# Reordering the first stage of an mLSTM block with adaptive norm: transfers, roots, modulation sums and one pair of small matmuls

**Trace summary.** The page is one execution under the profiler, slowest core; times in us unless marked ns, Lnnn a source line. Parts: engine busy times, 40 slices in busy tenths (PEclk is TensorE's granted clock), DMA queues, the critical chain, the costliest instruction groups (busy, mean ns, idle before and its releaser), DMA issues.

```text
span 1087.3 us, 14704 instructions
## 1 busy us (share of the span) xinstructions
PE 1072.2 (99%) x5139; PEld 901.3 (83%) x5139; DVE 728.5 (67%) x1289; ACT 447.4 (41%) x824; POOL 167.8 (15%) x149
## 2 busy tenths in 40 slices
PE   6999999999999999999999999999999999999997
PEld 6888888888888888888888888888888888888886
DVE  6846777477478627888666676756667465844666
ACT  7852232322234216754343333334333325444435
POOL 3752221212326423310000000000000000000000
PEclk9999999999999999999999999999999999999999
DMA  9425453532543423115536435453643879665544
GB/s 377 171 78 170 127 189 97 150 126 59 169 126 91 165 75 136 59 43 200 187 114 214 154 124 177 154 177 116 211 158 113 304 269 396 216 193 193 194 155 156
DMA packets 88091, 178.94 MB, mean 165 GB/s; under 512 B 8377, under 2 KB 31545, under 8 KB 86993
## 3 DMA queue, kind: packets, MB, share of 16 engines
q1 hardware_dynamic: 87104, 176.63, 48.3%
q0 software_dynamic: 480, 1.09, 0.3%
q10 hardware_dynamic: 432, 0.27, 0.1%
HBM read 135.97 MB, written 40.16 MB: 162 GB/s over the span
## 4 chain that ended last, share of the span: by engine, by line
PE 98%; DVE 1%; DMA 0%; ACT 0%; issue 0%; DVEq 0%
PE OP L2388 27%; PE OP L2088 21%; PE O L2388 15%; PE ST L2388 6%; PE DC L2388 5%; PE AD L2388 5%; PE O L2088 3%; PE ST L2088 3%; PE AD L2088 2%; PE DC L2088 2%; PE O L2245 1%; PE O L2261 1%; PE DC L2261 1%; PE ST L2136 1%; PE ST L2228 1%; PE OP L2162 1%
## 5 line engine op out<-in xcount | busy, mean ns | idle before, releaser
L1853 DVE TENSOR_TENSOR dL<-dF,dH 128x1024 fp32r<-128x1024 f32 x77 | 93.0, 1223 | 69.8 <-ACT dH L1235 69.1
L2088 PE MATMUL OP<-wH,hH 128*128 128x512 f32 (+1 forms) x360 | 135.0, 375 | 0.1
L2088 PE MATMUL OP<-wH,hL 128*128 128x512 f32 (+1 forms) x360 | 132.0, 367 | 0.0
L2088 PE MATMUL OP<-wL,hH 128*128 128x512 f32 (+1 forms) x360 | 131.7, 366 | 0.0
L1235 ACT CAST dH<-dF 128x1024 fp32r<-128x1024 f32 x77 | 79.8, 1051 | 89.1 <-DMA dF<-w_units 37.8
L2388 PE MATMUL OP<-tH,wsH 128*128 128x512 f32 x264 | 102.7, 389 | 0.0
L2388 PE MATMUL OP<-tL,wsH 128*128 128x512 f32 x264 | 102.7, 389 | 0.0
L2388 PE MATMUL OP<-tH,wsL 128*128 128x512 f32 x264 | 102.7, 389 | 0.0
L2088 PEld LDWEIGHTS OP<-wH,hL 128*128 128x128 f32 x360 | 67.8, 188 | 11.3
L2088 PEld LDWEIGHTS OP<-wH,hH 128*128 128x128 f32 x360 | 67.9, 189 | 10.3 <-issue 0.3
L2088 PEld LDWEIGHTS OP<-wL,hH 128*128 128x128 f32 x360 | 68.0, 189 | 10.0
(11 more groups left out here) (344 smaller groups left out, 2642.2 us busy)
## 6 DMA issues: line engine op xcount, KB each, us to landing
raw<-w_units SPq DMA_DIRECT2D x76, 512.0 KB, 4.8
dF<-act_mid SPq DMA_DIRECT2D x77, 256.0 KB, 2.9
ada<-ada_rest SPq DMA_DIRECT2D x64, 256.0 KB, 2.9
wst<-w_units SPq DMA_DIRECT2D x44, 256.0 KB, 4.9
down_mid<-wst SPq DMA_DIRECT2D x22, 512.0 KB, 3.2
dF<-down_mid SPq DMA_DIRECT2D x44, 256.0 KB, 2.9
dF<-w_units SPq DMA_DIRECT2D x33, 256.0 KB, 5.6
ada<-ada_first SPq DMA_DIRECT2D x8, 1024.0 KB, 10.1
```

The lines of the kernel that those rows point to most:

```text
L1853: nc.vector.tensor_tensor(dL[g][:], dF[g][:], dH[g][:].bitcast(F32), ALU.subtract).then_inc(d_L, 1)
L2088: ins = nc.tensor.matmul(out_ap, lhs[a], rhs[b], start=(n == 0 and i == 0), stop=(last and i == 2))
```

**Timings so far.**

- median of 3 runs: 1089.62 us (1089.36 to 1090.15)
- profiled execution: 1089.08 us, span 1087.3 us
- PE busy: 1072.2 us, 99% of the span
- DVE / ACT / POOL busy: 67% / 41% / 15%
- share of PE in the chain that ended last: 98%
- granted TensorE clock: 0.999

**Computes.**

```python
c_act = jax.nn.silu(c)
mod = c_act @ ada_w[layer] + ada_b[layer]
sh1, sc1, g1, sh2, sc2, g2 = [m[:, None, :] for m in jnp.split(mod, 6, axis=-1)]
h = rms_norm(x) * (1.0 + sc1) + sh1
y = mlstm_mixer(h, w_in, b_if, norm_w, w_out)   # q, k, v, o, gates = split(h @ w_in)
x = x + g1 * y
h = rms_norm(x) * (1.0 + sc2) + sh2
x = x + g2 * swiglu(h, w_gate_up, w_down)
return rms_norm(x) * final_norm_w
```

**Patch.**

- c is loaded first on SyncE's queue; before, ScalarE issued it on its own queue, ahead of b1.
- The order of the loads on SyncE's queue becomes: c, x 0 to 2, modulation weights 0, x 3 to 7, the first half of the first projection weights (raw), the gates' weights, modulation weights 1, 2, the second half of raw, modulation weights 3 and so on. Before, modulation weights 1 and the gates' weights went ahead of x 7 and raw.
- ScalarE takes the root of tile t before it evacuates the transposes of tile t-2.
- VectorE makes the sum of block 1 after the last diagonal, in three pieces around the evacuations of tiles 6 and 7; before, pieces of it followed diagonals 5, 6 and 7.
- GpSimd splits raw before the gates' weights.
- TensorE issues the `mod_columns` of block 1 inside block 0, after the six q and k matmuls of its second half; before, it stood ahead of block 0. The wait for the split gates' weights moves behind the q and k matmuls of block 0's first half.

```diff
--- before.py
+++ after.py
@@ -465,17 +465,16 @@
                     sp.wait_ge(acc0_ok, N1 * (k - 3))
                 sp.dma_start(ada0[:, k % 4], ada_first[k]).then_inc(ada0_in[k % 4], 16)
 
+            sp.dma_start(craw[:], c_col).then_inc(c_in, 16)
             for t in range(NT):
                 sp.dma_start(xin[:, t, :], x[t]).then_inc(x_in[t], 16)
                 if t == 2:
                     ada_first_tile(0)
-                if t == 6:
-                    ada_first_tile(1)
-                    sp.dma_start(wg_raw[:], w_gates).then_inc(wg_in, 16)
             load_unit(0, (0,))
-            for k in range(2, KD):
+            sp.dma_start(wg_raw[:], w_gates).then_inc(wg_in, 16)
+            for k in range(1, KD):
                 ada_first_tile(k)
-                if k == 3:
+                if k == 2:
                     load_unit(0, (1,))
                 if k == 6:
                     load_unit(1, (0,))
@@ -729,15 +728,15 @@
                 nc.gpsimd.tensor_tensor(cols_of(hL, k, half), cols_of(xnT, k, half), cols_of(hH, k, half).bitcast(F32),
                                         ALU.subtract).then_inc(m_L, 1)
 
+            first_high()
+            for c in range(4):
+                first_low(c)
             pool.wait_ge(wg_in, 16)
             pool.wait_ge(wg_zero, 1)
             wgH, wgL = (gate_weights[:, :, c:c + GATE_ROWS] for c in (0, 64))
             nc.gpsimd.tensor_copy(wgH, wg_raw[:]).then_inc(wg_H, 1)
             pool.wait_ge(wg_H, 1)
             nc.gpsimd.tensor_tensor(wgL, wg_raw[:], wgH.bitcast(F32), ALU.subtract).then_inc(wg_L, 1)
-            first_high()
-            for c in range(4):
-                first_low(c)
             for k in range(KD):
                 for half in range(2):
                     low1(k, half)
@@ -905,7 +904,6 @@
                         act.wait_ge(*free)
                     nc.scalar.copy(piece(wH[:, slot(k), :], i), piece(raw, i)).then_inc(w_H, 1)
 
-            act.dma_start(craw[:], c_col).then_inc(c_in, 16)
             act.dma_start(b1[:], ada_first_b).then_inc(b1_in, 16)
             act.wait_ge(c_in, 16)
             nc.scalar.activation(cact[:], craw[:], ACT.Silu).then_inc(c_act, 1)
@@ -952,9 +950,9 @@
                 if t:
                     act.wait_ge(n_ms, t)
                 square(t, xin[:, t, :])
+                root(t)
                 if t >= 2:
                     evac_xT(t - 2)
-                root(t)
             act.wait_ge(b1_ok, 1)
             mod_columns(0)
             modulate(0, 0)
@@ -1436,11 +1434,11 @@
                     evac_xT(t - 2)
                 if 1 <= t <= 3:
                     sum1(0, 3 * (t - 1), min(3 * t, KD))
-                if t >= 5:
-                    sum1(1, 2 * (t - 5), 2 * (t - 4))
+            sum1(1, 0, 3)
+            evac_xT(NT - 2)
+            sum1(1, 3, 6)
+            evac_xT(NT - 1)
             sum1(1, 6)
-            evac_xT(NT - 2)
-            evac_xT(NT - 1)
             for k in range(2, KD):
                 sum1(k)
             dve.wait_ge(bif_in, 32)
@@ -2139,8 +2137,6 @@
                         ins.then_inc(n_tr, 1)
                     if t == 4:
                         mod_columns(0)
-                mod_columns(1)
-                pe.wait_ge(wg_L, 1)
                 ws = unit_weights(0, 2 * DK)
                 for k in range(KD):
                     if k % 4 == 0:
@@ -2158,6 +2154,10 @@
                                         hs, k, k, last)
                             if last:
                                 ins.then_inc(qk_mm, 1)
+                        if k == 0 and half == 0:
+                            pe.wait_ge(wg_L, 1)
+                        if k == 0 and half == 1:
+                            mod_columns(1)
                         for i in range(2):
                             ins = nc.tensor.matmul(OP[half][:], gate_weights[:, k, :], hs[i], start=(k == 0 and i == 0),
                                                    stop=(last and i == 1))
```

**After the run.** Change in run time: +0.30%.

The kernel after the change took 1092.22 us (median of 7 runs, 1091.85 to 1094.16), the kernel before, run beside it, 1089.36 us (7 runs, 1088.02 to 1090.15): a ratio of 1.0030, 95% interval 1.0020 to 1.0039, that is 2.9 us slower. The profiled span grew from 1087.3 to 1090.5 us, TensorE's busy time from 1072.2 to 1074.2 us, though the program has the same 5139 matmuls: some of them ran slower.

The account below looks back on a forecast made before the run. TensorE was taken to set the end, so only time ahead of its first work and holes until block 2 count: -1.2 + 2.7 + 0.3 = +1.8 us, less some 0.3, gives +1.5 us, 1091.1 us, range 1089.2 to 1092.6 us.

Parts of the forecast that it names:

- The earlier start: Ahead of TensorE's first transposes: c lands 1 to 1.5 us sooner, x 0 becomes the limit, stage starts 1.2 us earlier.
- The chain behind the moved matmuls: From block 1's matmuls against ones over ScalarE and GpSimd to block 1: 3.95 us, starting block 1 2.7 us later.
- 0.3 us less for the matmuls no longer ahead of block 0: Ahead of block 0: removing block 1's matmuls against ones from there takes some 0.3 us off the sum.
- 0.3 us more at block 2: At block 2: pieces of ScalarE and GpSimd stand behind one another, a further loss of 0.3 us.
- the strongest way to the other side: Whole start moves over 3 us, first transposes at 1.8 us a tile, not 3.5: about 1088.4 us; chance of faster 0.07.

**Why the prediction was wrong about the outcome.**

The main cause of the 2.9 us is the place of two small matmuls, those that add block 1's modulation sum over the partitions, behind the six q and k matmuls of block 0's second half. With this placement alone in the kernel before, the time rose by 4.5 us. It costs twice: block 1 waits for a chain of 3.85 us over ScalarE and GpSimd that now starts late, and in the idle time TensorE's granted clock fell from 1.00 to 0.50 for about the first eight matmuls of block 1. The prediction had the first cost and not the second: it forecast 1.5 us more, within 0.2%.

- **The earlier start** was forecast at 1.2 us, by c landing sooner and x 0 as the next limit. Right: c took 1.8 us from issue to its use and not 4.0 us, ScalarE then waited for x 0, and the transposes started at 7.09 us instead of 8.62 us, 1.5 us earlier. The second tile's transposes took 2.62 us instead of 2.18 us, so 1.10 us were left from the third tile on.
- **The chain behind the moved matmuls** was forecast at 3.95 us, with TensorE standing idle ahead of block 1. Right: 28.55 to 32.40 us, 3.85 us. (The prediction's own rows, 30.37 to 32.93 us and 1.3 us for the low part, add up to 3.86 us and not 3.95 us.) From the start of block 0's second half to block 1 it took 5.34 us instead of 2.66 us, 2.7 us more; less the gain of 1.1 us, that is the 1.56 us by which block 1 started late.
- **0.3 us less for the matmuls no longer ahead of block 0** was wrong. Block 0's first half did start earlier, but its second half waited for the low part of h (0.71 us idle ahead of 27.06 us), as the prediction itself said, and the moved matmuls stand behind the second half. With the placement alone in the kernel before, that half started only 0.1 us earlier.
- **0.3 us more at block 2**, for ScalarE and GpSimd standing behind one another, did not come: block 2 followed its matmuls against ones without a wait. Slow matmuls did not hide it, for with the waits filled and the clock at 1.00 block 2 started 4.14 us after block 1, where the kernel before took 4.10 us. The two small errors cancel, which is luck.
- **The step that failed is what was left out of the sum: the clock.** The forecast priced block 1 at full speed, 4.1 us, right behind a hole that it had forecast itself. The granted clock was 1.00 up to the hole and 0.50 behind it, for eight matmuls at 0.43 us instead of 0.23 us each, and block 1 took 5.72 us, 1.6 us more. Sum: -1.1 + 2.7 + 1.6 = 3.2 us, the shift of block 2 and of the end of the span in the profiled executions (2.9 us by the medians). Without the last term the forecast was 1.5 us, within 0.2%; with it the change is slower by 0.3%. 1091.1 us was forecast and 1092.22 us measured; that this lies inside the range does not save the sum, which had no term and no rival for the clock.

That idle time, and not the early start, the transfers or contention, brings the slow matmuls, was shown twice. With the waits of the changed kernel filled by repeated gates' matmuls, block 1 started no earlier and took 4.14 us instead of 5.72 us, the granted clock stayed at 1.00 and the time was 1.4 us over the kernel before instead of 2.9 us (the intervals just overlap, the length of block 1 does not depend on them). With the hole of the placement alone filled in the same way, block 1 took 4.11 us instead of 5.48 us. The Trainium skill, in "TensorE: Matmul & The Clock Gate", section "Part 1: The HAM clock gate", says that the array's clock has two levels, full and half, and is at the lower one after the engine has been idle for a while. The trace agrees on the levels, 1.00 and 0.50, and on the idle time ahead of the fall; the idle stretches here, 1.32 and 0.85 us in the one kernel and 2.18 us in the other, are shorter than the one that the page gives, and there the measurement decides.

That the place decides was shown from the other side. With the same matmuls moved up by six, between the halves of block 0, and all else as in the change, the time was level with the kernel before (ratio 1.0004, 0.9995 to 1.0014). It was not better, although the stage started earlier: block 1, behind the matmuls against ones of block 2, then waited for VectorE's sum of block 2, which ended at about 30.3 us in that kernel as in the one before. The chain over ScalarE and GpSimd would have let it start little sooner, at an estimated 30.6 us instead of 30.87 us (GpSimd began the low part at 29.27 us, and with the placement alone block 1 started 1.32 us after that step began). The sums are VectorE's own sequence, 3.8 us a block, and the change has block 1's begin later (at 22.27 us instead of 18.88 us), behind the last diagonal.

What the prediction named as the strongest way to the other side, a start over 3 us earlier with the first tile's transposes at the later ones' pace, did not come: they took 3.75 us after the change as before it.

What stays open: how the gain splits among c's queue, x 7, raw and the order of roots. With c's transfer moved alone the kernel took 1.2 us less (ratio 0.9991, 0.9982 to 1.0001, so not clear of no gain), 0.6 us of it visible at blocks 1 and 2; roots, splits and the later sum of block 1 were not tried alone. Both costs of the placement are read from profiled executions, one of each kernel; by the medians each is known to about 1 us only.

**What to carry to other kernels.**

Before a small operation is moved down the list of an engine that is hardly ever idle, follow what hangs on it through the other engines: here some 0.5 us of matmuls, moved down behind fourteen others, opened waits of 2.2 us in all, and moved down behind only eight they cost nothing. And a wait of TensorE is to be priced with what follows it: if the forecast opens a hole of two microseconds, add the matmuls behind it at half clock as a term or as a rival, and look for its sign, one form of matmul at 0.43 us where it was 0.23 us. An earlier start is worth only as much as the next sequence allows, here VectorE's sums in the kernel with the better placement.

**What the runs showed of the hardware that was not expected.**

- Two short waits cost the clock as one longer one did. In the changed kernel TensorE idled 1.32 us, ran its matmuls against ones (busy 0.6 us), idled 0.85 us, and the granted clock fell to 0.50; with the placement alone it idled 2.18 us in one piece, and it fell too; with a single idle of 1.21 us (the matmuls between the halves) it stayed at 1.00. This is one profiled execution of each. The price was 1.6 us in the first case and 1.4 us in the second, by the length of block 1.
- At the very start the first tile's transposes took 3.4 to 3.75 us and those from the third tile on 1.95 to 2.05 us, one tile starting 1.8 us after another, in all kernels, while the granted clock of these stretches reads 1.00 (8.6 to 12.6 us in the kernel with the placement alone and its hole filled). The second tile took between 1.95 and 2.99 us in the profiled executions. The column does not show this slow start, and its end moves from one execution to another.
- The same 4 KB transfer landed 1.8 us after its issue as the first of its queue, with the loads of x behind it, and 4.0 us after it on another queue beside three 512 KB transfers issued at the same time. The queue alone does not explain it: b1, 8 KB, stayed on ScalarE's queue, and landed 2.0 us after its issue (at 0.76 us) in the kernel after and 4.9 us after it (at 1.20 us) in the kernel before. Whether the order or the time of the issue counts was not tried.
